# A first norm's scale and shift computed on TensorE, and its sums of squares on VectorE

### What is the reference?

```python
mod_x = silu(c) @ w_ada + b_ada          # w_ada: 1024 x 6144
mod_c = silu(c_ctx) @ w_ada + b_ada
sh1x, sc1x, g1x, sh2x, sc2x, g2x = split(mod_x, 6)
sh1c, sc1c, *_ = split(mod_c, 6)
hx = rmsnorm(x, norm1_g) * (1 + sc1x) + sh1x
hc = rmsnorm(ctx, norm1_g) * (1 + sc1c) + sh1c
# hx, hc go through w_in: q, k (a short convolution, then silu), v, gates, and the rest
# then: mLSTM in both directions, spatial gating, projections, gated residual,
# a second norm, SwiGLU, gated residual, final rmsnorm
```

### Which lines change?

The tiles of `w_ada` for scale and shift now arrive as they lie in memory, with the 1,024 input features on partitions (blocks `sc` and `sh`, eight of each). TensorE multiplies each 128 x 128 piece of them, as the stationary operand and in plain float32, with two columns that hold silu(c) and silu(c_ctx): 64 matmuls for the scale at the kernel's start, 64 for the shift after each of the first four jobs of chunk 1. VectorE reads the sums from PSUM bank 7. All squares are made by ScalarE and added by VectorE, in wide pieces. Seven later tiles of `w_ada` (`ADA_POOL`), which GpSimd and ScalarE shared, go to VectorE's fused product and sum. The broadcast of silu(c_ctx) is gone. GpSimd's first work is then the low parts of the `u` weights. The diff, cut to its core:

```diff
 def stream_order():
 
-    seq = [("ada", SC1 + i) for i in range(KT)]
+    seq = [("sc", i) for i in range(KT)]
     for i in range(4):
         seq += [("xt0", i), ("wk", i)]
     seq += [("xt1", i) for i in range(KT // KCH[1][3])]
-    seq += [("ada", SH1 + i) for i in range(KT)]
+    seq += [("sh", i) for i in range(KT)]
...
-EARLY = [("wk", i) for i in range(4)] + [("ada", SC1 + 1), ("ada", SC1 + 3)]
+EARLY = [("wk", i) for i in range(4)] + [("sc", 6), ("sc", 7)]
...
+            def modulation(kind, k):
+
+                un = (kind, k)
+                pe.wait_ge(*arrived(un))
+                for n in range(KT):
+                    i = mm(B[7][:, 2 * n:2 * n + 2], raw_of(un)[:, n * P:(n + 1) * P], cst2[:, k, :],
+                           start=(k == 0 and n == 0), stop=(k == KT - 1), skip_group_check=True)
+                i.then_inc(made[PLACE[un][0]], 1)
+
+            pe.wait_ge(s["silu_ct"], 1)
+            for k in range(KT):
+                modulation("sc", k)
...
-            for n in range(4):
-                i = mm(B[n][:, :], one_row[:, :], cond_row[:, n * HALF:(n + 1) * HALF], start=True, stop=True)
...
+                        if cc == 1 and j < 4:
+                            if j == 0:
+                                pe.wait_ge(s["rss_read"], 2)
+                            for k in range(2 * j, 2 * j + 2):
+                                modulation("sh", k)
                 if cc == 0:
 
                     pe.wait_ge(s["own_sq"], 1)
+                    pe.wait_ge(s["a1_made"], 1)
...
+            def square(cc, ui):
+
+                if (cc, ui) in squared:
+                    return
+                w, _, _, kts = KCH[cc]
+                un = ("xt%d" % cc, ui)
+                act.wait_ge(*arrived(un))
+                if len(squared) >= 2:
+                    act.wait_ge(s["sq_used"], sq_steps(*squared[-2]))
+                go(sq[len(squared) % 2][:, 0:kts * w], raw_of(un)[:, 0:kts * w], ACT.Square).then_inc(s["sq_made"], 1)
+                squared.append((cc, ui))
...
+            act.wait_ge(s["condt_in"], 16)
+            go(cst2[:, :, :], cst2[:, :, :], ACT.Silu).then_inc(s["silu_ct"], 1)
             act.wait_ge(s["small_in"], 32)
             act.wait_ge(s["ones_set"], 4)
             nc.scalar.copy(wg_hl[:, :, 0:16], wg[:, :, :]).then_inc(s["wg_hi"], 1)
             nc.scalar.copy(wg_h0[:, :, 0:16], wg[:, :, :]).then_inc(s["wg_hi"], 1)
-            for k in (0, 2):
-                ada_sum(SC1 + k, True)
+            square(0, 0)
+            for n in range(2):
+                act.wait_ge(s["cB_done"], n + 1)
+                go(cBx[:, n * HALF:(n + 1) * HALF], B[5 + n][:, :], ACT.Silu).then_inc(s["silu_c"], 1)
...
-            pool.wait_ge(s["silu_c"], 4)
-            for k in range(0, KT, 2):
-                ada_products(SC1 + k, True)
-            squares(0)
-            squares(1)
-            for k in range(0, KT, 2):
-                ada_products(SH1 + k, True)
-            squares(2)
-            squares(3)
-            for n in ADA_POOL:
-                ada_products(n)
...
+            def add_squares(cc, ui):
+
+                w, _, _, kts = KCH[cc]
+                n, a = kts * w, acc[cc % 2]
+                q = sq[len(summed) % 2]
+                before = sq[(len(summed) + 1) % 2]
+                summed.append((cc, ui))
+                if ui == 0:
+                    return
+                if ui == 1 and cc >= 2:
+                    dve.wait_ge(s["rss_done"], (1, 3)[cc - 2])
+                dve.wait_ge(s["sq_made"], len(summed))
+                v.tensor_tensor(a[:, 0:n], (before if ui == 1 else a)[:, 0:n], q[:, 0:n], ALU.add).then_inc(s["sq_used"], 1)
+                dve.wait_ge(s["sq_used"], sq_steps(cc, ui))
+                if ui == KT // kts - 1:
+                    while n > 2 * w:
+                        n //= 2
+                        do(v.tensor_tensor(a[:, 0:n], a[:, 0:n], a[:, n:2 * n], ALU.add))
+                    v.tensor_tensor(a[:, 0:w], a[:, 0:w], a[:, w:2 * w], ALU.add).then_inc(s["acc_made"], 1)
...
-            dve.wait_ge(s["silu_c"], 2)
-            ada_tiles(range(SC1, SC1 + KT))
...
+            both = B[7][:, 0:2 * KT].rearrange("p (k c) -> p k c", c=2)
+            dve.wait_ge(*taken(("sc", KT - 1)))
+            do(v.tensor_tensor(a1[:, :, :], both.rearrange("p k c -> p c k"),
+                               bada[:, SC1:SC1 + KT].unsqueeze(1).to_broadcast([P, 2, KT]), ALU.add))
+            v.scalar_tensor_tensor(a1[:, :, :], a1[:, :, :], 1.0, vec[:, V_N1:V_N1 + KT].unsqueeze(1).to_broadcast([P, 2, KT]),
+                                   ALU.add, ALU.mult).then_inc(s["a1_made"], 1)
...
+            for job in range(KJOBS):
+                evacuate(job)
+            dve.wait_ge(*taken(("sh", KT - 1)))
+            v.tensor_tensor(b1[:, :, :], both, bada[:, SH1:SH1 + KT].unsqueeze(2).to_broadcast([P, KT, 2]), ALU.add)\
+                .then_inc(s["b1_made"], 1)
...
@@ after keys_low(3) and while the results of chunk 2 are moved out @@
+            ada_tiles(ADA_POOL[:3])
+                if job % 2:
+                    ada_tiles(ADA_POOL[3 + (job - 2 * KJOBS) // 2 * 2:][:2])
...
             part = w_ada[:, i * P:(i + 1) * P].T
+        elif kind in ("sc", "sh"):
+            part = w_ada[i * P:(i + 1) * P, (SC1 if kind == "sc" else SH1) * P:][:, :UNIT]
```

More of the change, by code:

```diff
@@ L67, with sq_steps @@
 MIX_FIRST = 3
-ADA_BOTH = tuple(range(SC1, SC1 + KT)) + tuple(range(SH1, SH1 + KT))
-ADA_SUMS = tuple((n, True) for n in ADA_BOTH if n % 2 == 0) + tuple((n, False) for n in ADA_POOL)
+def sq_steps(cc, ui):
+    return sum(KT // kts - 1 for _, _, _, kts in KCH[:cc]) + max(1, ui)
 def stream_order():
-    seq = [("ada", SC1 + i) for i in range(KT)]
+    seq = [("sc", i) for i in range(KT)]
     for i in range(4):
@@ L132 @@
 WHOLE = ("wq", "vb", "gb", "pb")
-SPLITS = [u for u in SEQ if u[0] != "ada" and u[0] not in WHOLE and not u[0].startswith("xt")]
+SPLITS = [u for u in SEQ if u[0] not in ("ada", "sc", "sh") and u[0] not in WHOLE and not u[0].startswith("xt")]
 SPLIT = {u: n for n, u in enumerate(SPLITS)}
@@ L186, in build_program @@
     xot_d = dram("xot", [P, KT, W])
-    cond = dram("cond", [1, 2 * D])
+    cond = dram("cond", [1, D])
+    condt = dram("condt", [P, KT, 2])
     const_d = dram("consts", [P, NCONST])
@@ L263, in build_program @@
     one_row = sb_at("one_row", [1, P], c0)
-    cond_row = sb_at("cond_row", [1, 2 * D], c0 + 512)
-    acc = [sb_at("acc%d" % b, [P, XW], c0 + 13440 + 1600 * b) for b in range(2)]
-    sqo = sb_at("sqo", [P, KT, W], c0 + 16640)
+    cond_row = sb_at("cond_row", [1, D], c0 + 512)
+    acc = [sb_at("acc%d" % b, [P, w], c0 + 13440 + 4096 * b) for b, w in enumerate((UNIT, 2 * XW))]
+    sqo = sb_at("sqo", [P, KT, W], c0 + 26112)
     lnt = sb_at("lnt", [P, XW], c0 + 31232)
@@ L291, in build_program @@
     cbc = place(4096)
-    cBc = sb_at("cBc", [P, D], cbc)
     qc = sb_at("qc", [P, HEADS, P], cbc)
@@ L314, in build_program @@
     mod = sb("mod", [P, ADA])
-    modc = sb("modc", [P, 2 * KT])
+    cst2 = sb("cst2", [P, KT, 2])
     a1 = sb("a1", [P, 2, KT])
@@ L354, in build_program @@
     made = [sem("made%d" % i) for i in range(NRAW + NMORE)]
-    names = """const_in small_in cond_in f_sum own_in gain_in wsp_in xo_in out_done dve_own pool_own cB_done sq0_made
-        ones_set wg_hi wg_made silu_c hi_made used xa_hi_made sq_made sq_used rss_done rss_read
+    names = """const_in small_in cond_in condt_in f_sum own_in gain_in wsp_in xo_in out_done dve_own cB_done
+        ones_set wg_hi wg_made silu_c silu_ct hi_made used xa_hi_made sq_made sq_used acc_made rss_done rss_read
         r_made own_sq a1_made b1_made b_hi b_made hown_made hT_hi_made hT_made k_done k_evac shifted
@@ L363, in build_program @@
         gb_sig gb_used ga_sig o_sig ph_done T_made A_made A_hi_made A_lo_made den_made d_made dB_done uB_out rsd_made
-        rsB_done T_set T_sum ada_x ada_mul
+        rsB_done T_set T_sum
         y_sq yr_sqrt ya_made yaT_done yaT_hi yaT_made mg_made mT_done mT_hi_made mT_made x2_made x2_sq
@@ L414, in _ @@
         def _(sp):
+            sp.dma_start(cst2[:, :, :], condt).then_inc(s["condt_in"], 16)
             sp.dma_start(cond_row[:, :], cond).then_inc(s["cond_in"], 16)
@@ L433, in _ @@
                     sp.wait_ge(made[slot], before)
-                    last = next(o for o, at in PLACE.items() if at == (slot, before - 1))
-                    if last[0] == "xt0":
-                        sp.wait_ge(s["sq0_made"], last[1] + 1)
                 if slot >= NRAW and before == 1:
@@ L505, in transposed @@
                         i.then_inc(done, 1)
+            def modulation(kind, k):
[8 more added lines that the diff above has]
+                modulation("sc", k)
             pe.wait_ge(s["ones_set"], 1)
             pe.wait_ge(s["cond_in"], 16)
-            for n in range(4):
-                i = mm(B[n][:, :], one_row[:, :], cond_row[:, n * HALF:(n + 1) * HALF], start=True, stop=True)
```

(76 more changed lines are left out.)

### What does the profiler show before the change?

The page is one execution under the profiler, slowest core; times in us unless marked ns, Lnnn a source line. Parts: engine busy times, 40 slices in busy tenths (PEclk is TensorE's granted clock), DMA queues, the critical chain, the costliest instruction groups (busy, mean ns, idle before and its releaser), DMA issues.

```text
span 545.0 us, 6776 instructions; the slowest of 8 cores (539.4 to 545.0 us)
## 1 busy us (share of the span) xinstructions
PE 454.3 (83%) x1850; PEld 341.8 (63%) x1850; DVE 467.4 (86%) x583; ACT 283.2 (52%) x431; POOL 289.7 (53%) x129
## 2 busy tenths in 40 slices
PE   5049696929985999889999999997898899999993
PEld 1039695929933366477444788887666766666671
DVE  4989997999599889986779997889676499999994
ACT  3176217209625165786156731266564577666662
POOL 1787465971336033707033444315554399999960
PEclk9999988767777688878888888887787699999997
DMA  8667463714695458888949347917999689999901
GB/s 231 223 212 202 157 208 100 233 39 155 197 306 180 136 142 279 258 256 247 300 148 257 140 145 229 314 40 232 262 342 299 216 247 318 324 312 316 316 19 40
DMA packets 33159, 116.88 MB, mean 214 GB/s; under 512 B 3809, under 2 KB 4065, under 8 KB 33121
## 3 DMA queue, kind: packets, MB, share of 16 engines
q1 hardware_dynamic: 33122, 116.44, 67.7%
HBM read 115.90 MB, written 0.52 MB: 214 GB/s over the span
## 4 chain that ended last, share of the span: by engine, by line
PE 38%; DVE 17%; POOL 16%; issue 13%; DMA 8%; ACT 6%; SPq 1%; DVEq 0%; ACTq 0%; POOLq 0%
PE bank L473 22%; POOL wlo L1217 14%; PE bank L495 9%; DMA raw<-wts 8%; DVE wlo L1319 3%; DVE hown L1455 2%; ACT whi L892 2%; DVE junk L1345 2%; POOL acc L1256 2%; DVE xa_lo L1373 2%; PE bank L594 1%; PE bank L690 1%; PE bank L656 1%; PE bank L617 1%; SPq L447 1%
## 5 line engine op out<-in xcount | busy, mean ns | idle before, releaser
L1217 POOL TENSOR_TENSOR wlo<-raw,whi 128x1024 fp32r<-128x1024 f32 x68 | 193.2, 2863 | 163.7 <-ACT whi L892 163.7
L892 ACT CAST whi<-raw 128x1024 fp32r<-128x1024 f32 x124 | 128.7, 1049 | 79.7 <-PE bank L473 47.1
L1319 DVE TENSOR_TENSOR wlo<-raw,whi 128x1024 fp32r<-128x1024 f32 x56 | 133.7, 2406 | 25.0 <-ACT whi L892 24.6
L1345 DVE SCALAR_TENSOR_TENSOR junk<-raw,cBx 128x1024 bf16<-128x1024 f32 x39 | 61.6, 1615 | 11.0 <-DMA raw<-wts 6.0
L473 PE MATMUL bank<-xa_hi,whi 128*128 128x396 f32 (+2 forms) x128 | 45.0, 351 | 17.7 <-DVE gT L1390 14.8
L1470 DVE SCALAR_TENSOR_TENSOR cv<-kr,vec,cv 128x256 f32<-128x256 f32 (+1 forms) x40 | 44.6, 1140 | 2.9
L473 PE MATMUL bank<-whi,h2T_hi 128*128 128x512 f32 x88 | 37.5, 427 | 8.5 <-POOL wlo L1217 6.3
L473 PE MATMUL bank<-xa_lo,whi 128*128 128x396 f32 (+2 forms) x128 | 43.9, 343 | 0.0
L473 PE MATMUL bank<-xa_hi,wlo 128*128 128x396 f32 (+2 forms) x128 | 43.5, 340 | 0.0
L473 PEld LDWEIGHTS bank<-xa_hi,whi 128*128 128x128 f32 x128 | 28.1, 219 | 19.2 <-issue 18.8
L495 PE MATMUL bank<-raw,hown 128*128 128x512 f32 x64 | 36.6, 738 | 2.5 <-DMA raw<-wts 2.5
(11 more groups left out here) (309 smaller groups left out, 1042.3 us busy)
## 6 DMA issues: line engine op xcount, KB each, us to landing
raw<-wts SPq DMA_DIRECT2D x188, 512.0 KB, 6.1
raw<-xnat SPq DMA_DIRECT2D x10, 512.0 KB, 7.9
raw<-xtc SPq DMA_DIRECT2D x8, 396.0 KB, 5.4
early<-wts SPq DMA_DIRECT2D x6, 512.0 KB, 5.5
gain<-gains SPq DMA_DIRECT2D x3, 512.0 KB, 10.1
raw<-xtc SPq DMA_DIRECT2D x4, 264.0 KB, 2.6
raw<-xtc SPq DMA_DIRECT2D x2, 512.0 KB, 3.6
hown<-xot SPq DMA_DIRECT2D x1, 528.0 KB, 6.2
```

What stands on the lines that cost most here:

```text
L892: nc.scalar.copy(whi[n % NSPLIT][:, :], raw_of(un)[:, :]).then_inc(s["hi_made"], 1)
L1217: nc.gpsimd.tensor_tensor(lo[:, :], raw_of(un)[:, :], hi[:, :].bitcast(F32), ALU.subtract)\
L1319: v.tensor_sub(lo[:, :], raw_of(un)[:, :], hi[:, :].bitcast(F32)).then_inc(made[PLACE[un][0]], 1)
L1345: v.scalar_tensor_tensor(products(), raw_of(un)[:, :], 1.0, cBx[:, :], ALU.mult, ALU.mult, accum_out=mod[:, n:n + 1]).then_inc(done, 1)
```

### How fast was the old version?

| | before |
|---|---|
| time, median of three runs | 541.3 us |
| span of the profiled execution | 545.0 us (its cores: 539.4 to 545.0) |
| TensorE busy | 454.3 us (83%) |
| VectorE busy | 467.4 us (86%) |
| ScalarE busy | 283.2 us (52%) |
| GpSimd busy | 289.7 us (53%) |

### Did it help?

The edit cost 2.4% of the run time.

The changed kernel took 552.87 us (median of four runs, 550.76 to 555.96) against 541.97 us before, a ratio of 1.0241 with a 95% interval of 1.0182 to 1.0300. The kernel before has four runs here, one more than in the table ahead of the prediction. The 64 small matmuls of the shift are spread as 16 after each of the first four jobs of chunk 1. The forecast was 524 us, in a range of 514 to 534.

The account below looks back on a forecast made before the run. VectorE, 122.3 us busy up to 138 us, was taken as the bound, with TensorE taking over after the change. TensorE's 5 + 17 + 82 + 17 us end at 121 us, 17 less, so 541.3 - 17 gives about 524 us, range 514 to 534.

Parts of the forecast that it names:

- The scale's set takes 17 us, starts at 5 us and mostly hides under the first transfers: Kernel start, TensorE: 64 small matmuls at 0.26 us each, 17 us, mostly hidden; first xa_lo about 8 us sooner.
- A start at 5 us, 17 us of scale, 82 us of old work on TensorE and 17 us of shift end at 121 us: Stretch before the gate transposes: TensorE takes over as the bound and ends at 121 us against 138, 17 us less.
- The shift's set adds its 17 us in the middle of the second chunk: Second chunk, TensorE: 64 small matmuls at 0.26 us each add 17 us.
- VectorE is relieved: Up to 138 us: VectorE's load of 122.3 us falls by about 37 us, so it no longer bounds this stretch.
- What follows the stage is a chain of its own and moves as a whole: After the stage: everything moves forward by 17 us, from 541.3 to about 524 us; the granted clock may take some back.
- The way to the other side: TensorE, nearly gapless, granted about 0.7 instead of 0.89: stage ends near 152 us, kernel 555 us; chance of slower 0.05.

### Why was the prediction wrong?

The main cause of the loss is the 128 small float32 matmuls that make scale and shift on TensorE, 64 in a set for each: both results come later than before, and the engines wait for them. With 49 of the scale's and 49 of the shift's left out the kernel took 531.5 us, 21.3 us less than the changed kernel's 552.9 and 10.4 us less than the kernel before. The forecast had counted both sets, and yet missed, at these steps:

- *The scale's set takes 17 us, starts at 5 us and mostly hides under the first transfers.* It started at 8.0 us, with the first block, and took 27.4 us: 0.43 us a matmul, not 0.26. The price had been read from the gate transposes, which follow dense work on TensorE. The set runs at the lower of the clock's two levels: a weight load in it took 333 ns, against about 190 at the upper one. Idleness ahead of it is not the reason, for with 16 wide matmuls put right ahead of the set the granted clock fell from 1.00 to 0.50 within 4 us of small matmuls, with TensorE busy all the time, and the kernel took 553.6 us. This is the mis-sized term: 3.0 us of start and 10.4 us of length. Nor did the set hide: with 15 of its matmuls left the scale was made at 24.4 us instead of 35.9 and the kernel took 9.4 us less. The first `xa_lo` came 4.9 us later than before, where 8 us sooner was forecast.
- *A start at 5 us, 17 us of scale, 82 us of old work on TensorE and 17 us of shift end at 121 us.* This sum of busy times, as if TensorE took over without a gap, is the step that failed most after that. On the slowest core the stage ended at 154.8 us, 33.8 us later (at 150.5 by the median of the eight cores). Of these 13.4 are the scale's. The other 20.4: from 0 to 155 us TensorE was busy 132.97 us, so it was idle 22.0, 8.0 of them at the start and 14.0 after; and its work without the two sets was 88.5 us (132.97 - 27.4 - 17.1), 6.5 more than the 82 of the sum.
- *The shift's set adds its 17 us in the middle of the second chunk.* The size was right: 6.6 + 3.5 + 3.5 + 3.5 = 17.1 us on the slowest core, and about 14 on six of the eight. What was not priced is who waits for its result. Before, the shift was made at 85.6 us by VectorE, beside TensorE's matmuls of chunk 1; now it is made at 108.7 us, after jobs of chunk 1 in TensorE's queue. VectorE waited 33.1 us and ScalarE 38.4 us for it, and both make chunk 2's operands behind it. From the shift to the end of the stage it is still 46 us (52 before). In a kernel that makes chunk 2's operands ahead of the shift it was 38.6 us, so some 7.5 us of it is the engines' order of work. With 49 of the shift's matmuls left out it was made at 92.8 us and the kernel took 12.1 us less, 540.8 us.
- *VectorE is relieved.* Right, and by more than said: 122.3 us in the first 138 became 64.6 us in the first 155. The eight `hown` rows fell from 12.7 to 2.2 us (forecast: about 3), the sixteen `xa_lo` rows of 396 columns from 15.6 to 9.4 us (forecast: 6 us less). This relief is the likely reason why the kernel with few small matmuls beats the one before by 10.4 us, but nothing was run that shows it by itself or parts it.
- *What follows the stage is a chain of its own and moves as a whole.* It moved back instead of forward, and the runs bear the rest out only roughly. Between the two profiles' slowest cores the stage ended 17.3 us later, the first sums over the gates came 16.1 us later (178.7 against 162.6), the transposes of the second norm 6.1 us later (424.8 against 418.7). By the medians of the eight cores, which two late cores of the changed kernel hardly move, the stage ended 12.8 us later, and the kernel took 10.9 us more. Against the changed kernel, again by medians, the stage ended 12.2 us sooner with the shift's set cut, 5.8 with the scale's and 23.0 with both, and the kernels took 12.1, 9.4 and 21.3 us less. The forecast said that the granted clock might take something back; between these profiles it gave: over 180 to 430 us it was 0.92 to 0.96 on the eight cores after, and 0.79 to 0.88 before, and TensorE's busy time on the slowest cores was 207.6 us against 233.9. The profile before overstates this, as its mean clock over the whole kernel was 0.866 and that of 19 other runs of the same kernel 0.905 (of the four runs after, 0.922 to 0.943). Why the clock was granted higher is not settled.
- *The way to the other side*, a slower kernel because TensorE without gaps is granted 0.7 over the whole stretch, gave nearly the right time (555 us), but by luck. TensorE was not without gaps: it was idle for 22.0 of the first 155 us. The clock was not at 0.7 either. The profile's mean over that stretch is 0.90; since its column shows 1.00 over the scale's 27.4 us, where the durations are those of the lower level, 0.81 is a better estimate (0.90 less half of 27.4 / 155). And the time that a low clock cost there, it cost in the scale's own set.

### What carries over to other kernels?

A sum of one engine's busy times bounds a stage from below only; when work moves to an engine with an in-order queue, first find who waits for the result, and where in that queue it now comes out. Moving 24 fused products off a crowded VectorE relieved it by tens of microseconds and still lost, because both results now came later than they had (27.2 to 35.9 us, 85.6 to 108.7 us). Take the price of a small matmul from rows in the same surroundings: in a long run of small ones it was twice that among wide ones. And before comparing a place in two profiles, look at all cores: the slowest one after the change was 4.3 us later at the stage's end than the median of the eight, a third of the 12.8 us that were to be measured.

### What did the runs show of the hardware?

- A 128 x 128 float32 weight load with two moving columns took 0.22 us (two pairs of records) in most groups of 16 between wide matmuls and 0.43 us in a set of 64 of its own. Some groups of 16 were slow as well: the first, after a pause of TensorE, on two of eight cores. With sixteen bf16 matmuls of 512 columns ahead of it the set of 64 took 22.8 to 25.0 us on the eight cores instead of 27.4. On the slowest core the quicker pace lasted about 2 us; the granted clock then fell from 1.00 over 0.68 to 0.50 while TensorE was busy for all of the time.
- The clock column can mislead at the start of a profile: in the changed kernel it shows 1.00 from 8 to 36 us, with 129 records in 28 us; the kernel with the wide matmuls ahead shows 0.50 from 26 to 33 us with the same spacing (33 records in 7 us), and a record's duration there, 353 ns, equals the changed kernel's 352. The level can be read from the durations (weight loads of 333 ns at the lower, about 190 at the upper).
- With GpSimd silent, VectorE's operations of two tensor inputs became faster without any change to them: 1959 to 1223 ns for a 1,024-column low part, 1031 to 628 ns for a 396-column `xa_lo`, 1654 to 352 ns for a 132-column `hown` row. These are means. In the kernel before, the same `hown` operation took about 2,430 ns under GpSimd's products of 1,024 columns, which took about 2,390 ns each (14.33 us for six), and 343 ns once they had ended.
